# Stick-breaking weights on rows of queries: a running product along 1,024 keys instead of log-space sums on the matrix engine

**Profiler page.** One profiled execution on the slowest core, in us unless ns is written; L12 is line 12 of the kernel. 1 busy time (PEld: TensorE's weight loads), 2 busy tenths in 40 slices (PEclk: granted clock), 3 DMA queues, 4 the chain that ended last, 5 costly groups with the idle time before them and its releaser, 6 DMA issues.

```text
span 444.5 us, 7774 instructions; the slowest of 8 cores (440.6 to 444.5 us)
## 1 busy us (share of the span) xinstructions
PE 430.2 (97%) x2974; PEld 389.1 (88%) x2974; DVE 273.5 (62%) x597; ACT 220.9 (50%) x444; POOL 38.2 (9%) x58
## 2 busy tenths in 40 slices
PE   8899999999999999999999989999999999999992
PEld 7689997799977899887999989999999988889981
DVE  2695724574134543355887987864475887787773
ACT  4873422323233231255665665552386766666654
POOL 1005000100000010002222222230000000000001
PEclk9999999999999999999999999999999999999996
DMA  7993040232101100202140089997999999999401
GB/s 187 315 284 118 1 129 14 96 114 76 49 0 49 47 2 1 94 1 95 49 144 1 1 264 306 342 357 220 285 326 319 284 323 331 333 324 323 166 1 47
DMA packets 21477, 71.34 MB, mean 161 GB/s; under 512 B 2424, under 2 KB 3868, under 8 KB 21440
## 3 DMA queue, kind: packets, MB, share of 16 engines
q1 hardware_dynamic: 21152, 70.32, 49.0%
q10 hardware_dynamic: 288, 0.52, 0.3%
HBM read 70.31 MB, written 0.52 MB: 159 GB/s over the span
## 4 chain that ended last, share of the span: by engine, by line
PE 88%; DVE 4%; DMA 4%; ACT 2%; issue 1%; SPq 0%; POOLq 0%; POOL 0%; ACTq 0%; DVEq 0%
PE PS L1394 13%; PE PS L1380 10%; PE PS L1413 10%; PE PS L1439 9%; PE PS L1620 8%; PE PS L1640 7%; PE PS L1677 5%; PE PS L1351 4%; PE PS L1599 3%; PE PS L1481 3%; DMA XT<-in_xt 3%; PE PS L1570 2%; PE PS L1551 2%; PE PS L1584 2%; PE PS L1512 2%; PE PS L1428 2%
## 5 line engine op out<-in xcount | busy, mean ns | idle before, releaser
L1394 PE MATMUL PS<-HT,WA 128*128 128x512 f32 x288 | 70.6, 397 | 0.0
L1394 PEld LDWEIGHTS PS<-HT,WA 128*128 128x128 f32 x288 | 52.9, 188 | 12.8 <-issue 0.7
L1380 PE MATMUL PS<-WA,HT 128*128 128x256 f32 x384 | 47.9, 282 | 0.0
L1413 PE MATMUL PS<-WA,HT 128*128 128x256 f32 x384 | 47.4, 283 | 0.0
L1413 PEld LDWEIGHTS PS<-WA,HT 128*128 128x128 f32 x384 | 46.0, 188 | 0.9 <-issue 0.8
L1380 PEld LDWEIGHTS PS<-WA,HT 128*128 128x128 f32 x384 | 46.4, 188 | 0.5 <-issue 0.4
L1620 PEld LDWEIGHTS PS<-H,RBW 128*128 128x128 f32 x288 | 34.9, 190 | 1.4
L714 ACT ACTIVATE WA<-RA 128x1024 fp32r<-128x1024 f32 x23 | 24.2, 1050 | 23.2 <-DMA RA<-in_weights 12.9
L1620 PE MATMUL PS<-H,RBW 128*128 128x130 f32 x288 | 35.2, 275 | 0.0
L1311 POOL TENSOR_TENSOR WX<-WF,WX 128x260 fp32r<-128x260 f32 x32 | 25.1, 785 | 109.4 <-ACT WF L845 109.4
L943 DVE TENSOR_TENSOR WA<-RA,WA 128x1024 fp32r<-128x1024 f32 x23 | 28.0, 1219 | 4.3 <-ACT WA L714 4.1
(11 more groups left out here) (175 smaller groups left out, 787.2 us busy)
## 6 DMA issues: line engine op xcount, KB each, us to landing
RBW<-in_weights SPq DMA_DIRECT2D x72, 512.0 KB, 8.3
RA<-in_weights SPq DMA_DIRECT2D x48, 512.0 KB, 6.4
XT<-in_xt SPq DMA_DIRECT2D x7, 512.0 KB, 12.3
RA<-in_weights SPq DMA_DIRECT2D x4, 256.0 KB, 9.1
XO<-in_xt SPq DMA_DIRECT2D x1, 520.0 KB, 13.6
BT<-in_rel_win SPq DMA_DIRECT2D x1, 512.0 KB
GF<-in_norm_final_g SPq DMA_DIRECT2D x1, 512.0 KB, 8.0
XT<-in_xt ACTq DMA_DIRECT2D x1, 256.0 KB, 3.2
```

Of the source, the lines that this page charges most:

```text
L1380: last = pe.matmul(PS[:, groups[g][4], part % 2 * 256:(part % 2 + 1) * 256], HT[:, j, 4 * kh + k, part * P:(part + 1) * P], w[:, i, k, :], ...
L1394: last = pe.matmul(bank(groups[g][4]), w[:, i, k, :], HT[:, j, k, c * 512:(c + 1) * 512], start=k == 0 and i == j, stop=k == KT - 1 and i ...
L1413: last = pe.matmul(PS[:, groups[g][4], x * 256:(x + 1) * 256], HT[:, j, 4 * kh + k, kt * P:(kt + 1) * P], w[:, i, k, :], start=kh == 0 and ...
```

**Starting point.**

| what | before |
|---|---|
| time, median of 3 | 445.38 us (445.0 to 445.99) |
| profiled execution | 446.5 us, span of its slowest core 444.5 us |
| TensorE busy (matmuls) | 430.2 us, 97% of the span |
| VectorE, ScalarE, GpSimd busy | 273.5, 220.9 and 38.2 us |
| chain that ended last | TensorE 88%, VectorE 4%, DMA 4%, ScalarE 2% |
| stick-breaking stage | about 175 to 302 us |

**Reference program.**

```
def stick_breaking_attention(q, k, v):
    for t0 in range(0, S, Q_BLOCK):
        z = jnp.einsum('bqhd,bkhd->bhqk', qb, kb).astype(jnp.float32) * scale
        causal = kpos[None, :] < qpos[:, None]
        log_beta = jax.nn.log_sigmoid(z)
        log_keep = jnp.where(causal, jax.nn.log_sigmoid(-z), 0.0)
        after = lax.cumsum(log_keep, axis=3, reverse=True) - log_keep
        w = jnp.where(causal, jnp.exp(log_beta + after), 0.0)
        outs.append(jnp.einsum('bhqk,bkhd->bqhd', w, vb.astype(jnp.float32)))
...
merged = (gates[:, :, 0] * (y_diff @ w_branch_diff[layer])
          + gates[:, :, 1] * (y_sb @ w_branch_sb[layer]))
```

**Modification.** The branch now has the queries on the partitions and all 1,024 keys along the free axis, in ten items: two for the halo rows (36 rows that hold four heads' two rows each) and eight for the heads (128 rows). TensorE makes the scores of an item, or of two heads at once with 64 rows of the array each, in the same shapes as the differential branch. VectorE adds a mask to the last 256 keys. ScalarE makes two sigmoids, of -z and of z, VectorE runs one scan along the keys in reverse as a running product, in place, and GpSimd multiplies it, shifted by one key, with the sigmoid of z. TensorE transposes the item in eight blocks; ScalarE and VectorE read them as a high and a low part, and TensorE multiplies those with the values, 8 matmuls for a head. GpSimd puts the halo columns in. The suffix and prefix matmuls and their constants are gone. The keys of this branch are scaled before they are split, as the other branch's are, and the masks take 252 more columns of the packed input. The steps of the items are placed by a list with one entry for each part of the projections.

```
-PACK = [("sb_mask", 2 * Q), ("pad", KT), ("real", KT), ("keep", 1), ("g_ffn", KT), ("g_sub", 1),
+PACK = [("sb_mask", WIN), ("sb_mask_h", WIN), ("pad", KT), ("real", KT), ("keep", 1), ("g_ffn", KT), ("g_sub", 1),
...
     k_blocks("s", 0, 2)
     v_halves("s", 0)
     one("Q", "s", 0)
+    one("Q", "s", 1)
     k_blocks("s", 2, 3)
-    one("Q", "s", 1)
+    one("Q", "s", 2)
     k_blocks("s", 3, 4)
-    one("Q", "s", 2)
     one("Q", "s", 3)
     v_halves("s", 1)
     s.extend([("gate", b) for b in range(KT)])
...
-        QB = sbuf(three, "QB", [P, NPAIR, 2, 2 * Q], f32r)
-        ZC = sbuf(three, "ZC", [P, 4, 2 * Q])
-        AB = sbuf(three, "AB", [P, 2, 2 * Q])
-        WF = sbuf(three, "WF", [P, 3, 2 * Q])
-        WX = sbuf(three, "WX", [P, 3, 2, 2 * Q], f32r)
+        KEEP = sbuf(three, "KEEP", [P, 2, S + 1])
+        BETA = sbuf(three, "BETA", [P, 2, S])
+        four = ExitStack()
+        SU = sbuf(four, "SU", [P, 2, NH * Q])
+        four.close()
+        WX = sbuf(three, "WX", [P, KT, 2, Q], f32r)
+        WH = sbuf(three, "WH", [P, 2, KT, 2, 2 * HALO], f32r)
         YT = sbuf(three, "YT", [P, 2, Q])
-        SPR = sbuf(three, "SPR", [P, 4, 2, 2 * Q], f32r)
-        SU = sbuf(three, "SU", [P, 2, NH * Q])
...
-        order = [("sb", s) for s in range(-4, NT + 2)]
-        beside = [[x] for x in order[:16]] + [order[16:18], order[18:20], order[20:21], order[21:22]]
-        beside[1].insert(0, ("subln",))
-        for h in range(NH):
-            beside[3 + h // 2].append(("sub_y", h))
-        project_to(at["V", "s"][-1] + 1, beside)
-        read_late()
-        del order[:22]
-        main = [[x] for x in order]
-        slots_left = FIRST_HELD - n
-
-        steps_left, done = len(main) - 2, 0
-        for i in range(slots_left):
-            upto = steps_left * (i + 1) // slots_left
-            todo, done = main[done:upto], upto
-            project_to(n + 1, [sum(todo, [])])
-        project_to(n + 2, main[done:])
-        steps.append(("y_last",))
+        project_to(at["K", "s"][2], [[("subln",)]])
+
+
+        def many(*names):
+
+            return [(x.rstrip("0123456789"), int(x.lstrip("abcdefghijklmnopqrstuvwxyz_"))) for x in names]
+
+        project_to(FIRST_HELD + 2, [many(*x.split()) for x in (
+            "z0 sig0", "scan0 sub_y0 sub_y1", "z1 sig1 sub_y2 sub_y3", "scan1", "wt0 sig2", "scan2", "wt1", "",
+            "wav0 wt2", "y0", "wav1 z2 sig3", "y1 scan3 sig4", "scan4", "wt3", "z3 sig5", "wav2 wt4 scan5", "y2",
+            "wav3 z4 sig6", "y3 wt5 scan6 sig7", "scan7", "", "wt6", "", "", "wav4 wt7", "y4", "", "wav5 z5 sig8",
+            "y5 scan8 sig9", "scan9", "", "wt8", "", "wav6 wt9", "y6")])
...
+        def sb_item(x):
+
+            u, r = divmod(x, 5)
+            if r == 0:
+                return HROWS, 3 * u, None, 4
+            return P, 3 * u + 1 + (r - 1) // 2, 4 * u + r - 1, 4 + 2 * ((r - 1) % 2)
+
+        def sb_halo():
+
+            return PS[:, 3, :].rearrange("p (k r c) -> p k r c", k=KT, r=2)[:, :, :, 0:2 * HALO]
...
-                        if fam == "d":
-                            act.wait_ge(p_sc, 2 * i + part + 1)
-                        else:
+                        act.wait_ge(p_sc, 2 * i + part + 1 + (2 * NH if fam == "s" else 0))
+                        if fam == "s":
...
-                def sb(s):
...
+                    act.preload_act_table_set("sigmoid_and_others")
+
+                def sig(x):
+                    rows, g, _, b = sb_item(x)
+                    z = two_banks(b)[0:rows, :]
+                    act.wait_ge(b_m, g + 1)
+                    if x >= 2:
+
+                        act.wait_ge(b_w, x - 1)
+                        act.wait_ge(b_tr, 2 * (x - 1))
+                    act.activation(KEEP[0:rows, x % 2, 0:S], z, ACT.Sigmoid, scale=-1.0).then_inc(b_kp, 1)
+                    act.activation(BETA[0:rows, x % 2, :], z, ACT.Sigmoid).then_inc(b_be, 1)
+
+                def wt(x):
+                    _, _, h, b = sb_item(x)
+                    if h is None:
+                        act.wait_ge(b_tr, 2 * x + 2)
+                        if x:
+
+                            act.wait_ge(b_hc, NPAIR)
+                        act.activation(WH[:, 0, :, :, :], sb_halo(), ACT.Copy).then_inc(b_hh, 1)
+                        return
+                    if h:
+                        act.wait_ge(b_av, h)
+                    else:
+
+                        act.wait_ge(n_y, NH)
+                    for c in range(2):
+                        act.wait_ge(b_tr, 2 * x + c + 1)
+                        act.activation(WX[:, 4 * c:4 * c + 4, 0, HALO:Q],
+                                       bank(b + c).rearrange("p (k q) -> p k q", k=4), ACT.Copy).then_inc(b_wh, 1)
...
                     if kind == "K":
-                        if fam == "d":
-
-                            if g == 0:
-                                dve.wait_ge(s_rb, 1)
-                            dve.tensor_tensor(bank(b), bank(b), RB[:, at], ALU.mult).then_inc(p_sc, 1)
+                        if g == 0:
+                            dve.wait_ge(s_rb, 1)
+                        dve.tensor_tensor(bank(b), bank(b), RB[:, at], ALU.mult).then_inc(p_sc, 1)
...
-                def sb(s):
...
+                def z(g):
+                    dve.wait_ge(b_z, g + 1)
+                    if g % 3 == 0:
+                        at = PS[0:HROWS, 5, 512 - WIN:512]
+                        dve.tensor_tensor(at, at, sb_mask_h, ALU.add).then_inc(b_m, 1)
+                        return
+                    at = PS[:, 4:8, :].rearrange("p (r c) s -> p r c s", c=2)[:, :, 1, 512 - WIN:512]
+                    m = sb_mask.rearrange("p (r s) -> p r s", r=1).to_broadcast((P, 2, WIN))
+                    dve.tensor_tensor(at, at, m, ALU.add).then_inc(b_m, 1)
+
+                def scan(x):
+                    rows = sb_item(x)[0]
+                    dve.wait_ge(b_kp, x + 1)
+                    keep = KEEP[0:rows, x % 2, 0:S][:, ::-1]
+                    dve.tensor_tensor_scan(keep, keep, ones[0:rows, 0:1].to_broadcast((rows, S)), 1.0,
+                                           ALU.mult, ALU.mult).then_inc(b_sc, 1)
+
+                def wt(x):
+                    _, _, h, b = sb_item(x)
+                    if h is None:
+                        dve.wait_ge(b_hh, x // 5 + 1)
+                        dve.tensor_tensor(WH[:, 1, :, :, :], sb_halo(), WH[:, 0, :, :, :].bitcast(f32),
+                                          ALU.subtract).then_inc(b_hl, 1)
+                        return
+                    for c in range(2):
+                        dve.wait_ge(b_wh, 2 * h + c + 1)
+                        dve.tensor_tensor(WX[:, 4 * c:4 * c + 4, 1, HALO:Q],
+                                          bank(b + c).rearrange("p (k q) -> p k q", k=4),
+                                          WX[:, 4 * c:4 * c + 4, 0, HALO:Q].bitcast(f32),
+                                          ALU.subtract).then_inc(b_wl, 1)
+
+                def y(h):
+                    p, r = divmod(h, 2)
+                    dve.wait_ge(b_av, h + 1)
+                    dve.tensor_reduce(YT[0:64, 0, :], PS[64:P, 3, 0:2 * Q].rearrange("p (a q) -> p q a", a=2),
+                                      AX.X, ALU.add).then_inc(b_y1, 1)
+                    dve.wait_ge(b_y1, h + 1)
+                    dve.tensor_tensor(YT[0:64, 1, :], PS[0:64, 3, Q:2 * Q], YT[0:64, 0, :], ALU.add).then_inc(b_y2, 1)
+                    dve.wait_ge(b_y2, h + 1)
+                    dve.tensor_tensor(Y[64 * r:64 * r + 64, NH + p, :], PS[0:64, 3, 0:Q], YT[0:64, 1, :],
+                                      ALU.add).then_inc(b_y, 1)
...
+                def scan(x):
+                    rows = sb_item(x)[0]
+                    pool.wait_ge(s_z, 1)
+                    pool.wait_ge(b_sc, x + 1)
+                    pool.wait_ge(b_be, x + 1)
+                    pool.tensor_tensor(BETA[0:rows, x % 2, :], BETA[0:rows, x % 2, :], KEEP[0:rows, x % 2, 1:S + 1],
+                                       ALU.mult).then_inc(b_w, 1)
+
+                def wt(x):
+                    h = sb_item(x)[2]
+                    if h is None:
+                        return
+                    p, r = divmod(h, 2)
+                    pool.wait_ge(b_hl, h // NPAIR + 1)
+                    if h:
+                        pool.wait_ge(b_av, h)
+                    else:
+                        pool.wait_ge(n_y, NH)
+                    c = HALO * (p % 2)
+                    pool.tensor_copy(WX[:, :, :, 0:HALO].rearrange("p k a c -> p a k c"),
+                                     WH[:, :, :, r, c:c + HALO].bitcast(f32)).then_inc(b_hc, 1)
+
...
-                def sb(s):
...
+                def z(g):
+                    u, r = divmod(g, 3)
+                    if r == 0:
+
+                        pe.wait_ge(q_lo, 2 * (NH + 2 * u + 2))
+                        pe.wait_ge(*read(last_group("K", "s", 2 * u + 1)))
+                        if u:
```

(185 more changed lines are left out.)

59 lines of the change are left out of this document (6 added, 53 removed).

**Effect.** New time over old: 1.0087, so slower.

The changed kernel takes 450.05 us (median of 4 runs; 449.71 us without the longest of them) against 445.69 us before in the same comparison: a ratio of 1.0087, 95% interval 1.0061 to 1.0113, so it is slower by 0.9%.

What follows compares the result with a forecast made beforehand. The prediction took TensorE to set the pace: 13.9 + 0.3 - 8.0 = about 6 us less work, with 1 to 3 us of new holes about offsetting those that go away, giving 439.5 us, range 434.5 to 445.5.

Steps and rivals of the forecast that it cites:

- TensorE's work: Stick-breaking branch: 13.9 us of suffix and prefix matmuls removed, scores about even, 8 us of transposes added; about 6 us less.
- The new waits: TensorE between scores and transposes of the ten items: 1 to 3 us of new holes, about what goes away.
- The clock: TensorE where the change acts: busy all the time at full clock, 116 ns a matmul.
- The way to the other side: Late items: a slow scan or slowed GpSimd stalls TensorE 1 to 2 us each, about 449 us; chance of slower 0.12.
- GpSimd's pace: GpSimd's product for each of ten items: about 3 us for 1024 elements, 30 us in all, hidden.

**Why the prediction was wrong.**

The forecast was 439.5 us, faster with a chance of 0.82; the measured time was 450.05 us (449.71 by the three runs that the ratio goes by) against 445.69 us. The main cause is two holes that the new order of steps makes in TensorE's stream, 2.87 and 3.62 us on the slowest core, each followed by matmuls at a lower granted clock (0.62 and 0.67 in the stretches behind them) that cost another 1.60 us (4.53 against 2.93) and 2.56 us (8.10 against 5.54). Together that is 10.7 us, more than the 6.1 us of work saved and the 3.0 us of old holes that went away. Moving two entries of the step list, with the same computation, took the kernel to 0.992 of the time before (0.9892 to 0.9949), where the change as made stands at 1.0087.

- **TensorE's work: right.** The sum said 13.9 us of suffix and prefix matmuls less, scores even and 8 us of transposes more, about 6 us net. The timelines give 14.4 us less, scores 0.7 us more (11.9 against 11.2) and 7.5 us more for transposes: 6.1 us.
- **The new waits: this step failed.** The prediction expected 1 to 3 us of new holes, about as much as the 3 us that went away, and looked for them in the last items. The new holes were 7.7 us (2.87, 3.62, 1.01 and 0.18), and the two large ones came elsewhere. The first halo item's scores need the second query block, which the new order of projections puts only one part of a projection, 3 us, ahead of them; its high and low parts and halo copy came 2.87 us too late, behind the first block's and a weight split. Placing these scores one part later gave 445.44 us, a ratio of 0.9995. The second hole is a queue order: the transposes of the second halo item use the PSUM bank of head 3's output and wait until VectorE has read it; VectorE does that behind the mask of the next scores and behind a group of values, for which ScalarE first has to finish two sigmoids. ScalarE's timeline of the changed kernel, then VectorE's:

```profile
257.94 1.02 ACT L821 ACTIVATE KEEP<-PS 128x1024 f32<-128x1024 f32 x1 [7.89 <-DVE PS L1108]
258.86 1.02 ACT L822 ACTIVATE BETA<-PS 128x1024 f32<-128x1024 f32 x1
259.77 0.84 ACT L758 ACTIVATE VS<-PS,rr 128x256 fp32r<-128x256 f32 x2
```

```profile
257.21 0.70 DVE L1108 TENSOR_TENSOR PS<-PS,packed 128x512 f32<-128x512 f32 x1 [2.99 <-PE PS L1529]
260.65 0.88 DVE L997 SCALAR_TENSOR_TENSOR VS<-PS,rr,VS 128x256 fp32r<-128x256 f32 x2 [2.74 <-ACT VS L758]
261.55 0.43 DVE L1134 TENSOR_REDUCE YT<-PS 64x130 f32<-64x260 f32 x1
262.02 0.28 DVE L1137 TENSOR_TENSOR YT<-PS,YT 64x130 f32<-64x130 f32 x1
262.34 0.29 DVE L1139 TENSOR_TENSOR Y<-PS,YT 64x130 f32<-64x130 f32 x1
```

  The matmuls of head 3 were issued from 254.37 us for 1.2 us; their result was read 6 us later. With that reading put ahead of the mask, the hole was gone, and the stage 3.7 us shorter (446.27 us in one run).
- **The clock: left out.** The prediction took full clock for the whole stage, as the stretches before had it, and so priced a hole at its length. Here, on the slowest core, holes of 2.87 and 3.62 us cost 4.5 and 6.2 us. The Trainium skill, page "TensorE: Matmul & The Clock Gate", sections "Part 1: The HAM clock gate" and "Loop structure matters more than you think", tells of TensorE falling back to 1.2 GHz after idling; the trace agrees in kind, since the granted clock is 1.00 ahead of both holes and 0.62 and 0.67 behind them. It is not so on every core: on three of the eight the clock stayed at 1.00 behind the same 2.87 us hole, and their stage took 129.0 to 129.3 us, still longer than before (125.8 to 127.2).
- **The way to the other side: right time, other reason.** It named 449 us from a slow scan or product stalling each late item. The scan took 2.29 us and the product mostly 2.00 us, and the late items did not stall TensorE for them. Only with the second hole closed did a product that ran beside a scan hold TensorE up, once, for 1.87 us.
- **The ledger.** On the slowest cores the stage grew by 3.6 us (130.8 against 127.2): 6.1 us less work; 12.2 us of holes and slow clock (the 10.7 above, 1.0 and 0.2 us of small waits, and 0.4 us for the second halo item's transposes, 0.97 us instead of 0.61) against 3.0 us of holes before (1.2, 0.8, 0.5 and 0.5); and about 0.5 us that is not accounted for. The time itself grew by 4.0 us (449.71 against 445.69); the 0.4 us beyond the stage are not tied to anything.
- **The supply of weights: no part in it.** DMA is close to fully busy behind the stage, but with both moves the part from the output projection to the end took 137.4 us, as before (137.0).

With both holes closed some 3.8 us of waits remain in the stage, of 1.87 us and less, against 3.0 us in the kernel before. That is part of why it gains 0.8% and not the 1.4% of the forecast: 6.1 us less work and 0.8 us more waits make 5.3 us, the stage became 4.2 us shorter (123.0 against 127.2), and 1.1 us stay open.

**What to carry to other kernels.**

When work is moved between parts of a saturated TensorE stream, sum not only what it costs but, for each step of TensorE, who produces its operands and frees its bank, and what stands ahead of that producer in its own in-order queue. A reading of PSUM that frees a bank belongs right behind the matmuls that fill it, ahead of anything that waits for another engine. A hole of 3 us in such a stream can be worth more than 3 us: behind the first hole (2.87 us) the matmuls ran at a lower granted clock on five of the eight cores, behind the second (3.6 us) on all eight, and the slowest core sets the time. Two moved entries of a step list turned +0.9% into -0.8%.

**What the runs showed of the hardware.**

- Idle TensorE and the clock. Gaps of 3.61 and 3.62 us were followed on every core by slower matmuls (48 took 7.03 to 8.22 us in the changed kernel instead of 5.54). Gaps of 2.4 to 2.9 us went either way: behind 2.87 us the same twelve matmuls took 4.30 to 4.53 us on four cores and 2.97 or 2.98 us on three; without the early table load, behind 2.42 to 2.61 us, they took 4.16 to 4.53 us on four cores and 2.96 to 2.99 us on the other four. Gaps of 1.16 and 1.87 us were not followed by a lower clock: twelve took 2.98 us, and 48 took 5.54 us.
- The scan against GpSimd. A scan of 1,024 elements took 2.29 us in the median and GpSimd's product of the same length 2.00 us, but each once took 4.04 us, when the other engine was at work (in two further products the surplus was 0.23 and 0.85 us). In the changed kernel the product began 0.10 us ahead of the last scan and ended at 294.48 us, and the scan took 4.04 us:

```profile
L1277 POOL TENSOR_TENSOR BETA<-BETA,KEEP x10: 1997/2000/4042, 198.6 to 296.8; 128x1024 f32<-128x1024 f32 x8, 36x1024 f32<-36x1024 f32 x2
...
L1114 DVE TENSOR_TENSOR_SCAN KEEP<-KEEP,ones x10: 2272/2292/4044, 196.2 to 292.6; 128x1024 f32<-128x1024 f32 x8, 36x1024 f32<-36x1024 f32 x2
```

```profile
292.48 2.00 POOL L1277 TENSOR_TENSOR BETA<-BETA,KEEP 128x1024 f32<-128x1024 f32 x1 [13.09 <-ACT BETA L822]
...
292.58 4.04 DVE L1114 TENSOR_TENSOR_SCAN KEEP<-KEEP,ones 128x1024 f32<-128x1024 f32 x1
```

  The Trainium skill, page "SBUF — State Buffer", section "SBUF: two separate sides", says that GpSimd and a VectorE instruction with two inputs in SBUF take turns on a shared pair of ports, the later one waiting for the whole of the other; the trace agrees: 4.04 us is close to the scan's 2.29 plus the 1.90 us that were left of the product. In the kernel with both moves this is the likely source of the 1.87 us wait for GpSimd: two products took 5.99 us together, the longer 4.04 us, and the first began 0.03 us behind a scan (260.97 against 260.94 us); the matmuls that waited for it began at 265.07 us. No run took it apart.
- GpSimd's pace. 260 elements took 785 ns on average before, which the prediction stretched to 3 us for 1,024; those took 2.00 us.
